# Transposes of the probabilities and their copies moved ahead of the weight chunk in the attention steps

**Profile.** One profiled execution on the slowest core, in us unless ns is written; L12 is line 12 of the kernel. 1 busy time (PEld: TensorE's weight loads), 2 busy tenths in 40 slices (PEclk: granted clock), 3 DMA queues, 4 the chain that ended last, 5 costly groups with the idle time before them and its releaser, 6 DMA issues.

```text
span 1718.9 us, 20309 instructions
## 1 busy us (share of the span) xinstructions
PE 1347.9 (78%) x8918; PEld 918.9 (53%) x8918; DVE 617.8 (36%) x821; ACT 418.8 (24%) x570; POOL 9.9 (1%) x64
## 2 busy tenths in 40 slices
PE   8999978676656755566666557589999999999998
PEld 7999724142212212221222122168988889898886
DVE  5666501001100110010011001057866676686665
ACT  5754400000000000000000000054544335443441
POOL 2000000000000000000000000000000000000000
PEclk9999989898777888777888878899999999999999
DMA  9545799999999999999999999994555655345660
GB/s 302 174 144 218 320 414 427 428 427 427 428 427 427 428 429 427 427 428 427 427 427 427 428 429 427 419 314 153 172 193 181 214 172 187 109 144 175 196 210 35
DMA packets 132233, 540.07 MB, mean 314 GB/s; under 512 B 8528, under 2 KB 90800, under 8 KB 108080
## 3 DMA queue, kind: packets, MB, share of 16 engines
q1 hardware_dynamic: 132128, 538.76, 79.2%
q10 hardware_dynamic: 16, 0.00, 0.0%
HBM read 537.69 MB, written 1.05 MB: 313 GB/s over the span
## 4 chain that ended last, share of the span: by engine, by line
PE 53%; DMA 36%; DVE 4%; SPq 3%; ACT 2%; issue 2%; DVEq 0%
DMA big<-in_w_dram 35%; PE bank L1758 8%; PE bank L2074 8%; PE bank L104 7%; PE bank L106 7%; PE bank L105 7%; PE bank L1787 4%; PE bank L2075 4%; SPq L95 3%; PE bank L592 1%; PE bank L1108 1%; PE bank L555 1%; PE bank L1720 1%; PE bank L1713 1%; DVE lo_b L335 1%
## 5 line engine op out<-in xcount | busy, mean ns | idle before, releaser
L1758 PE MATMUL bank<-big,xe 128*32 128x512 f32 x1984 | 283.9, 736 | 253.7 <-DMA big<-in_w_dram 253.7
L1758 PEld LDWEIGHTS bank<-big,xe 128*32 128x32 f32 x1984 | 77.9, 132 | 457.8 <-issue 457.8
L335 DVE TENSOR_TENSOR lo_b<-raw_b,hi_b 128x2048 fp32r<-128x2048 f32 x90 | 205.6, 2290 | 108.9 <-ACT hi_b L321 108.9
L1850 DVE TENSOR_TENSOR x<-bank,x 128x512 f32<-128x512 f32 x60 | 41.5, 691 | 526.1 <-PE bank L1702 526.1
L2074 PE MATMUL bank<-xT,hi_b 128*128 128x512 f32 x576 | 204.3, 398 | 0.0
L321 ACT CAST hi_b<-raw_b 128x2048 fp32r<-128x2048 f32 x91 | 172.9, 1904 | 20.5 <-PE bank L106 20.4
L1787 PE MATMUL bank<-big,gT 128*32 128x512 f32 x936 | 131.7, 713 | 52.8 <-DMA big<-in_w_dram 52.8
L2075 PE MATMUL bank<-xT,lo_b 128*128 128x256 f32 x576 | 161.7, 281 | 0.0
L2074 PEld LDWEIGHTS bank<-xT,hi_b 128*128 128x128 f32 x576 | 108.2, 188 | 26.4
L2075 PEld LDWEIGHTS bank<-xT,lo_b 128*128 128x128 f32 x576 | 108.8, 189 | 0.6
L1787 PEld LDWEIGHTS bank<-big,gT 128*32 128x32 f32 x936 | 36.8, 128 | 133.2 <-issue 133.2
(11 more groups left out here) (337 smaller groups left out, 2178.0 us busy)
## 6 DMA issues: line engine op xcount, KB each, us to landing
big<-in_w_dram SPq DMA_DIRECT2D x190, 2048.0 KB, 20.7
raw_b<-in_w_ffn_in_dram SPq DMA_DIRECT2D x44, 1024.0 KB, 5.1
raw_b<-in_w_ffn_out_dram SPq DMA_DIRECT2D x22, 1024.0 KB, 5.1
raw<-in_w_in_dram SPq DMA_DIRECT2D x15, 1024.0 KB, 9.3
raw_b<-in_b_w_in_dram SPq DMA_DIRECT2D x10, 1024.0 KB, 5.2
raw_b<-in_w_mix_out_dram SPq DMA_DIRECT2D x8, 1024.0 KB, 5.0
raw_b<-in_a_w_in_dram SPq DMA_DIRECT2D x7, 1024.0 KB, 12.5
raw<-in_w_out_dram SPq DMA_DIRECT2D x4, 1024.0 KB, 5.5
```

The source lines that it names most:

```text
L335: dve.tensor_tensor(self.lo[i % NRAW], self.raw[i % NRAW], self.hi[i % NH].bitcast(F32), ALU.subtract).then_inc(*self.s_lo.up(i))
L1758: last = pe.matmul(hb.t[32 * e:32 * e + 32, :], xe[:, k, 32 * e:32 * e + 32], each[e][k // 4][:, k % 4 * 512:(k % 4 + 1) * 512], start=(k ...
```

**Starting point.**

| what | value |
|---|---|
| median of 3 runs | 1720.98 us (1720.72 to 1723.72) |
| the profiled execution | 1720.13 us, its span 1718.9 us |
| TensorE busy | 1347.9 us, 78% of the span |
| VectorE busy | 617.8 us, 36% |
| ScalarE busy | 418.8 us, 24% |
| chain that ended last | TensorE 53%, DMA 36%, VectorE 4%, SyncE's queue 3% |

**Task.**

```
s = einsum('bqhd,bkhd->bhqk', qb, k) * scale        # scores
p = softmax(where(causal, s, -inf))                 # probabilities
o = einsum('bhqk,bkhd->bqhd', p, v)                 # values
```

**Modification.** In `pe_attend` the block that takes a bank for the probabilities of unit s-2 and transposes them goes in front of `fill[s]`. In `dve_attend` the block that copies them out of the bank goes in front of `fill[s]`. `act_attend` is not changed. No instruction is added or taken away.

```diff
@@ pe_attend @@
-        for go in fill.get(step, ()):
-            go()
         if 0 <= step - 2 < len(a.units):
             u = step - 2
...
                 last = pe.transpose(b.t[:, i:i + P], a.p[u % 4][:, i:i + P], ident[:, :])
             last.then_inc(*a.s_p_turned.up(a.base + u))
+        for go in fill.get(step, ()):
+            go()
         for job, k in a.ripe(step):
```

**Forecast.** The prediction took TensorE to bound the attentions, its idle time being winnable, and DMA the experts. Terms -1.5 - 0.1 + 0.7 - 2.6 + 1.0 = -2.5 us took the median 1720.98 to 1718.5 us, range 1716.5 to 1720.8.

**Outcome.** The edit hardly moved the run time (-0.16%).

The changed kernel takes 1718.74 us (median of 16 runs, 1716.89 to 1722.62), the kernel before 1722.63 (16 runs, 1719.98 to 1723.86) beside it on the same chip. The ratio is 0.9984, 95% interval [0.9977, 0.9991]: 0.16% faster, inside the 0.2% that the prediction called no change. (The ratio and its interval are worked out over all the runs; the quotient of the two medians alone would be 0.9977, that of the two means 0.9983.) In the profiled executions the span falls by 2.0 us.

What follows compares the result with a forecast made beforehand.

Steps and rivals of the forecast that it cites:

- D: End of mem0 or moba step 16: one more stretch at the lower clock, 1.5 us, giving 1720.0 us; chance 0.06.
- mem0: mem0, steps 4 to 6: split waits behind the copy of unit 2, later work 0.7 us late; +0.7 us, ends -1.0 and +0.7.
- mix, step 5: Copy of unit 2 goes into VectorE's 2.95 us wait, so TensorE's idle 1.50 us before the values goes: -1.5 us.
- mix, steps 6 to 15: No idle TensorE to win up to step 10; steps 10 to 15 together -0.1 us, ends -0.6 and +0.35.
- Passing on through the experts: Experts' weight stream starts with mix's product `mT`, so the 1.6 us gained in mix reach the end of the rounds.
- I see nothing that would add to it: mem0, steps 4 to 6: the reason given for +0.7 us as the upper end of the loss.
- moba, steps 3, 7 and 11: Waits of 0.85, 0.97 and 0.96 us go, 0.25 returning in step 12: -2.6 us, ends -2.8 and -1.8.
- moba, step 16: Transposes of unit 14 wait for a bank read by VectorE's L681, with the chunk behind them: +1.0 us, ends 0 and +1.05.
- B: mem0 and moba step 16: the new waits, 1.7 us of losses, don't come, giving 1716.8 us; chance 0.14.
- C: Experts: the 1.6 us gained in mix don't get through the full weight stream, giving 1720.1 us; chance 0.07.
- F: VectorE reaches the copies no earlier, being held before them, so nothing moves: 1721.0 us; chance 0.04.
- E: Mix and moba: waits like step 16's at six step heads, about 1.05 us each, +6.3 us, 1724.8 us; chance 0.05.

Runs made afterwards that it cites:

- the wait filled: Changed kernel with ten unread identity transposes on TensorE in mem0, ahead of its wait for the first output: 1717.27 us, ratio 0.9976 to the kernel before.
- putting that one turn back: Changed kernel with TensorE's projection again ahead of the transposes of unit 14 in step 16 of moba: 1716.50 us, ratio 0.9968 to the kernel before.
- both mends: Changed kernel with VectorE's mem0 split in step 3 and, in moba step 16, TensorE's projection ahead of unit 14's transposes: 1713.73 us, again 1715.01 us.
- the split in step 3: Changed kernel with VectorE's split of mem0 laid into step 3 instead of step 4: 1714.86 us, ratio 0.9959 to the kernel before.
- TensorE's order alone: Changed kernel with VectorE's old order restored in all three attentions, only TensorE's transposes staying moved: 1723.91 us, ratio 1.0008 to the kernel before.

**Why the prediction was right, and what lay under it.**

The time, 1718.7 us, is that of the forecast (1718.5) and within its range, partly by luck: the forecast was counted from the median of three runs, 1720.98, and that of sixteen is 1722.63. From there it would have been 1720.1, still within the range. The patterns of rows that it named for its own sum are all there, and so is one that it named as a sign of being wrong, a stretch at 0.50 that was not there (D). The sum of -2.5 us came out as -2.0 in the profile, but its terms did not come out as stated; the waits of TensorE were priced too low in mix and moba, and the clock's share in mem0 was left out.

**mix, step 5: -1.5 stated, -1.75 measured.** The values of unit 2 start 41.27 us behind the first score before (97.30 - 56.03) and 39.52 after. Of the 0.25, 0.08 was there already at the values before these (37.23 and 37.15 us behind the first score). The rows show where the rest is from. Idle time is counted from the end of one group to the start of the next, but in a dense row of work the groups overlap: the four transposes at 94.47 last 0.61 us, and the next group starts 0.44 us after them. That is 0.17 us, lost at each wait. And the group behind a wait is itself longer: 1.10 us for eight value matmuls with a wait ahead, 1.00 without; 0.66 against 0.56 for four. So a wait costs its idle time and up to 0.27 us; the last 0.1 shows only behind the values, where the scores of step 6 are 1.83 us ahead. The Trainium skill (TensorE: Matmul & The Clock Gate, Step-by-step: what each phase is for) says that one matmul's drain runs under the next one's fill, which a lone matmul can't have; the two differences here agree with it in kind.

**mix, steps 6 to 15: -0.1 stated for steps 10 to 15, "no idle TensorE to win" up to 10.** From the scores of step 6 to the values of step 10 another 0.3 us were gained, spread at some 0.06 a step (the lead grows from 1.83 us to 2.11), and steps 10 to 15 gained the 0.1 forecast. Its parts came out too: the projection behind `oT` starts 0.34 us later relative to step 10 (0.35 forecast), and the 0.44 us of the transposes of unit 11 come back behind it. What the 0.06 are I did not test.

**Passing on through the experts: right.** mem0 begins 1.76 us earlier (1168.84 against 1170.60), and the experts take 1010.19 in both. In other profiles this stage is anywhere from 1009.4 to 1012.5, whatever the kernel, so a single pair shows little more than that nothing was held back.

**mem0: +0.7 stated, +2.91 measured; the order's part is right, and the rest is the clock, rival D, which the forecast left out of its sum.** From the first score to the projection L104 it is 25.77 us before (1196.37 - 1170.60) and 26.43 with the wait filled, at full clock: +0.66 by the order. In the changed kernel it is 27.54, and the 1.11 more are the value matmuls (1.97 for 1.10) and the transposes (0.69 for 0.44). Behind L104 the stage has 20.04 us at full clock, 20.75 before, 21.89 after. So within the stage the clock cost 0.7 us before and 3.0 after: 0.66 + 3.0 - 0.7 = 2.9. Up to the first score of moba, with the 0.39 given back, it is 0.65 + 1.87 = 2.5. The step that failed is the line "I see nothing that would add to it", and the bound of +0.7 with it. D gave one more stretch, 1.5 us, at a chance of 0.06. But the stretch here was 10 and 7 us long in the two profiles of the changed kernel, where it was 3 before, and the rows that gave D its price were those of this very place.

**moba, steps 3, 7 and 11: -2.6 stated, -3.8 measured.** Counted from the stage's first score, the values come 1.08 us earlier in step 3, 1.33 more in step 7 and 1.55 more in step 11; 0.12 come back in step 12, where 0.25 were forecast. The idle times were 0.85, 0.97 and 0.96 us. With 0.27 each for what a wait costs beside its idle time the sum would have been -0.85 - 0.97 - 0.96 + 0.12 - 0.1 - 0.8 = -3.6. It is the same mis-sizing as in mix, three times over, and the end of -2.8 was too near.

**moba, step 16: +1.0 stated, +1.01 measured**, by putting that one turn back (84.01 and 83.00). Cause, place and size are shown. What the prediction had not joined to it is the clock: of the six profiles with this 0.85 us wait and the whole new order of moba, three have the stage at 84.0 and three at 85.6, and in each of the latter a stretch at 0.50 begins right behind the wait.

**The rivals.** B is refuted as a description of the changed kernel (both losses came), yet it describes the kernel with both mends: it forecast 1716.8 without the losses, and 1713.7 and 1715.0 were measured. Lower, since the waits removed in mix and moba were worth more (-2.2 and -3.8 us), and since mem0, which B leaves as it was, gained 1.4 us up to the first score of moba. C and F are refuted by the table. E's mechanism is the one at step 16 and nowhere else; of its six places there was one. D is confirmed in mem0 and is a matter of chance in moba.

**Why two errors made a right number.** In the profile, mix and moba together gained 1.8 us more than forecast; mem0 with the stretch up to moba lost 1.8 more (2.5 for 0.7); and the start, which the change does not touch, was 0.45 longer by chance. That makes -2.0 of -2.5. The range held for that reason, and not because each term was known.

**Of the Trainium skill's rule in the prediction** (TensorE: Matmul & The Clock Gate, Loop structure matters more than you think: VectorE's copy between matmuls does not break the array's warmth; a long DMA wait does): the only thing on which TensorE waited at the end of mem0 was VectorE, the waits were 0.6 to 1.4 us, and the clock fell. Filling one wait with work kept it up. On the page the next matmuls follow immediately, and here they waited for VectorE. For such waits the measurement decides against the rule as the prediction used it, by which D would be nothing.

**What stays open.** When the clock falls is not settled. The end of mem0 had its stretch in all eight profiles in which three waits of 0.59 to 1.41 us stood there, and in one of the five in which one of them was taken away or filled (the split in step 3, both mends twice, TensorE's order alone, the filled wait); the same wait in moba or mix is followed by one in some profiles only. Nor does it take all three waits: in the two profiles of the changed kernel the clock fell 0.4 and 1.9 us behind the end of the wait of 1.4 us, before the last of the three was over, and the earlier fall was the longer stretch. The 0.3 us by which step 11 gained more than step 3 has no row of its own either.

**What to carry to other kernels.**

Look at the producer and the consumer of a hand-over together, stage by stage: over the whole kernel the transposes on TensorE moved alone gave nothing (1.0008), the copy on VectorE moved alone lost 0.34%, and both together gained 0.16%. But in mem0 the transposes alone were the better half, because the copy, moved as well, held up a split that could have run. Price a wait on TensorE at its idle time plus what the rows beside it show for lost overlap and restart (here up to 0.27 us), and where waits stand close together, price the clock that follows: at the end of mem0 it cost 1.9 us in one profile and 0.5 in another, beside 0.65 for the order. Measure such a cost up to a point behind which nothing is made good, not to the end of the stage. When a reordering gains less than its waits promise, look in each stage for the one place where it does harm; two one-line mends of such places took the gain here from 0.16% to about 0.4%, most of it by the split of mem0.

**What the runs showed of the hardware.**

- Waits of TensorE for VectorE of 0.6 to 1.6 us were followed by stretches of 3 to 10 us at granted clock 0.50, with TensorE busy throughout much of them; a stretch of 3 us in dense work cost 1.5 to 1.6 us. One of 3 us at the end of mem0 cost nothing up to moba, where TensorE would have waited for VectorE instead (0.71 and 0.79 us).
- They don't come every time. The same program with the same waits had moba at 84.01 in one profile and 85.60 in the other, and mix, unchanged, at 104.4 or 105.9. Differences of 1.6 us between single profiles of this kernel are therefore no finding until the windows of the granted clock have been compared.
- Ten transposes that nobody reads, 1.26 us of work put into a wait, shortened mem0 by 1.6 to 3.0 us against the two profiles without them, and the time up to the first score of moba by 0.5 to 1.9 us.
